# Expert SwiGLU tiles: the last 512 inner columns first, the first 1024 in one pass, and the down product in that order

**Trace summary.** One profiled execution on the slowest core, in us unless ns is written; L12 is line 12 of the kernel. 1 busy time (PEld: TensorE's weight loads), 2 busy tenths in 40 slices (PEclk: granted clock), 3 DMA queues, 4 the chain that ended last, 5 costly groups with the idle time before them and its releaser, 6 DMA issues.

```text
span 1586.4 us, 19893 instructions
## 1 busy us (share of the span) xinstructions
PE 1453.5 (92%) x7153; PEld 1167.5 (74%) x7153; DVE 1096.4 (69%) x1423; ACT 769.4 (48%) x795; POOL 38.0 (2%) x61
## 2 busy tenths in 40 slices
PE   3999975999999978999999769999999999999996
PEld 1784344899999966677887547787877877877874
DVE  1689864333434368787888648787787887887786
ACT  1420252331322245555555236676676676675663
POOL 1000000000000011000000010000000000000000
PEclk7999988899999989899999969999999999999998
DMA  9789941313433223222122206797887987977982
GB/s 343 277 326 334 356 160 51 134 57 130 159 132 126 81 81 115 74 62 78 63 103 92 69 27 250 277 348 276 303 329 275 321 293 285 365 275 271 354 280 86
DMA packets 136277, 318.02 MB, mean 200 GB/s; under 512 B 5951, under 2 KB 42119, under 8 KB 130087
## 3 DMA queue, kind: packets, MB, share of 16 engines
q1 hardware_dynamic: 132992, 310.14, 55.0%
q0 software_dynamic: 2384, 5.54, 1.1%
q10 hardware_dynamic: 855, 1.74, 0.3%
HBM read 315.63 MB, written 1.77 MB: 200 GB/s over the span
## 4 chain that ended last, share of the span: by engine, by line
PE 83%; DVE 8%; ACT 5%; issue 3%; DMA 1%; ACTq 0%; DVEq 0%
PE ps L247 22%; PE ps L249 22%; PE ps L248 22%; PE ps L1333 3%; PE ps L1655 3%; PE ps L1287 3%; DVE wl L231 2%; PE ps L1540 2%; ACT wh L225 1%; DMA vec<-in_conv_dw 1%; PE ps L1571 1%; PE ps L1544 1%; DVE x L329 1%; DVE yacc L1216 1%; DVE xn L328 1%
## 5 line engine op out<-in xcount | busy, mean ns | idle before, releaser
L231 DVE TENSOR_TENSOR wl<-raw,wh 128x2048 fp32r<-128x2048 f32 x253 | 575.3, 2288 | 157.6 <-ACT wh L225 157.2
L225 ACT ACTIVATE wh<-raw 128x2048 fp32r<-128x2048 f32 x253 | 483.6, 1916 | 282.2 <-PE ps L249 259.4
L247 PE MATMUL ps<-wh,xgh 128*128 128x512 f32 x480 | 193.5, 403 | 10.2 <-DVE yacc L1216 5.1
L249 PE MATMUL ps<-wh,xgl 128*128 128x512 f32 x480 | 190.3, 396 | 0.0
L248 PE MATMUL ps<-wl,xgh 128*128 128x512 f32 x480 | 190.2, 396 | 0.0
L247 PE MATMUL ps<-hTh,wh 128*128 128x384 f32 x480 | 164.6, 343 | 0.5 <-ACT hf L288 0.4
L248 PE MATMUL ps<-hTl,wh 128*128 128x384 f32 x480 | 163.3, 340 | 0.0
L249 PE MATMUL ps<-hTh,wl 128*128 128x384 f32 x480 | 163.2, 340 | 0.0
L247 PEld LDWEIGHTS ps<-wh,xgh 128*128 128x128 f32 x480 | 90.4, 188 | 35.9 <-issue 8.1
L249 PEld LDWEIGHTS ps<-wh,xgl 128*128 128x128 f32 x480 | 90.4, 188 | 21.9
L248 PEld LDWEIGHTS ps<-wl,xgh 128*128 128x128 f32 x480 | 90.5, 189 | 20.3
(11 more groups left out here) (287 smaller groups left out, 2336.1 us busy)
## 6 DMA issues: line engine op xcount, KB each, us to landing
raw<-in_moe_w SPq DMA_DIRECT2D x180, 1024.0 KB, 5.7
raw<-in_ada_w SPq DMA_DIRECT2D x48, 1024.0 KB, 7.2
raw<-in_ffn_w SPq DMA_DIRECT2D x33, 1024.0 KB, 5.7
raw<-in_conv_pw SPq DMA_DIRECT2D x12, 1024.0 KB, 9.2
raw<-in_mla_wo SPq DMA_DIRECT2D x8, 1024.0 KB, 4.9
raw<-in_mla_wuq SPq DMA_DIRECT2D x8, 768.0 KB, 4.7
gate<-gates_dram POOLq DMA_DIRECT2D x8, 512.0 KB, 4.8
raw<-in_mla_wukv SPq DMA_DIRECT2D x8, 512.0 KB, 3.7
```

The source lines that it names most:

```text
L225: act.activation(wh[:, split_no(s) % HL, :], raw[:, s % RAW, :], ACT.Copy).then_inc(hi_made, 1)
L231: eng.tensor_tensor(wl[:, split_no(s) % HL, :], raw[:, s % RAW, :], wh[:, split_no(s) % HL, :], ALU.subtract).then_inc(lo_made, 1)
L247: nc.tensor.matmul(out_, sh, mh, start=start, stop=False)
L249: return nc.tensor.matmul(out_, sl, mh, start=False, stop=stop)
```

**Starting point.**

| | us |
|---|---|
| median of three runs | 1588.62 (1585.98 to 1590.49) |
| the profiled execution, its own time | 1588.19 |
| its span | 1586.4 |
| PE busy | 1453.5 (92%) |
| DVE busy | 1096.4 (69%) |
| ACT busy | 769.4 (48%) |

**Task.**

```
def swiglu(t, w1, w3, w2):
    return (jax.nn.silu(t @ w1) * (t @ w3)) @ w2

def moe_swiglu(h, w_router, w1, w3, w2):
    ...
    for e in range(N_EXPERTS):
        out = out + gates[:, e:e + 1] * swiglu(t, w1[e], w3[e], w2[e])
```

**Patch.** The chunks of a tile come in another order. Group 2 (inner columns 1024 to 1535) is first, chunks 0 to 3 into banks 4 and 5. Groups 0 and 1 are done together in chunks 4 to 11: four chunks of w1 and then four of w3, each with two rows of 1024 columns per partition (4 KB in place of 2 KB), into banks 0 to 3. The SiLU of the two is one instruction of 1024 columns after chunk 7; their two products come after chunk 11, and both turns after chunk 12. The down product begins with the inner rows of group 2 (`DOWN`). The selection matrix is turned in bank 5 in place of 4, and the waits of TensorE for `y_added` stand at chunks 4, 8 and 12 in place of 0, 4 and 12.

```diff
+    DOWN = (8, 10, 0, 2, 4, 6)
+    ORDER = (2, 0, 1)
...
-             ("ms", [P, 512], F32), ...
+             ("ms", [P, 1024], F32), ...
...
             def load_tile(t, e):
...
+                for i in range(4):
+                    w = (ew1, ew3)[i // 2]
+                    load(sp, MOE + i, w[:, e, 4 * (i % 2):4 * (i % 2) + 4, 1024:FE], as_rows(512, 4), (t, TILE_CH))
+                for i in range(8):
+                    w = (ew1, ew3)[i // 4]
+                    load(sp, MOE + 4 + i, w[:, e, 2 * (i % 4):2 * (i % 4) + 2, 0:1024], as_rows(1024, 2), (t, TILE_CH))
                 for i in range(6):
-                    load(sp, MOE + 4 * NG + i, ew2[:, e, 2 * i:2 * i + 2, :], as_rows(D, 2), (t, TILE_CH))
+                    f = DOWN[i]
+                    load(sp, MOE + 4 * NG + i, ew2[:, e, f:f + 2, :], as_rows(D, 2), (t, TILE_CH))
...
# ScalarE
                 for k in range(14 + 1):
-                    if k in (1, 5, 9):
-                        g = k // 4
-                        act.wait_ge(chunk_used, at(MOE + k + 1, L))
-                        act.wait_ge(sem("hm_made"), at(g + 1, (t, 3)))
-                        act.activation(ms[:, :], ps[:, 2 * (g % 2), :], ACT.Silu).then_inc(sem("ms_made"), 1)
-                    if k in (5, 9, 13):
-                        g = k // 4 - 1
-                        act.wait_ge(sem("hm_turned"), at(g + 1, (t, 3)))
-                        act.activation(hgh[:, 4 * g:4 * g + 4, :].rearrange("p a b -> p (a b)"), ps[:, 5 - g % 2, :],
-                                       ACT.Copy).then_inc(sem("hg_hi"), 1)
+                    if k == 1:
+                        act.wait_ge(chunk_used, at(MOE + 2, L))
+                        act.wait_ge(sem("hm_made"), at(1, (t, 3)))
+                        act.activation(ms[:, 0:512], ps[:, 4, :], ACT.Silu).then_inc(sem("ms_made"), 1)
+                    if k == 6:
+                        hidden_hi(0)
+                    if k == 7:
+                        act.wait_ge(chunk_used, at(MOE + 8, L))
+                        act.wait_ge(sem("hm_made"), at(2, (t, 3)))
+                        act.activation(ms[:, :], ps[:, 0:2, :].rearrange("p a b -> p (a b)"), ACT.Silu).then_inc(sem("ms_made"), 1)
+                    if k == 13:
+                        hidden_hi(1)
+                        hidden_hi(2)
                     make_hi(act, MOE + k + 3, L)
...
# VectorE
+                def product(i):
+
+                    g = ORDER[i]
+                    dve.wait_ge(sem("ms_made"), at((1, 2, 2)[i], (t, 2)))
+                    dve.wait_ge(chunk_used, at(MOE + (4, 12, 12)[i], L))
+                    if i == 2:
+                        dve.wait_ge(sem("hm_turned"), at(1, (t, 3)))
+                    o = (0, 0, 512)[i]
+                    dve.tensor_tensor(hm[:, i % 2, :], ps[:, (5, 2, 3)[i], :], ms[:, o:o + 512], ALU.mult).then_inc(sem("hm_made"), 1)
...
                 for k in range(1, 15):
-                    if k in (3, 7, 11):
...
-                    if k in (5, 9, 13):
...
+                    if k == 3:
+                        product(0)
+                    if k == 6:
+                        hidden_lo(0)
+                    if k == 11:
+                        product(1)
+                        product(2)
+                    if k == 13:
+                        hidden_lo(1)
+                        hidden_lo(2)
                     make_lo(dve, MOE + k + 3, L)
...
# TensorE
                 for k in range(TILE_CH):
                     s = MOE + k
                     wait_parts(pe, s, L)
-                    if k in (0, 4):
-                        pe.wait_ge(sem("y_added"), at(k // 4 + 1, (t, 3)))
-                    if k == 8:
-                        pe.wait_ge(sem("hm_made"), at(2, (t, 3)))
-                    if k == 12:
-                        pe.wait_ge(sem("y_added"), at(3, (t, 3)))
-                    if k >= 12 and k % 2 == 0:
+                    if k == 2:
+                        pe.wait_ge(sem("selT_made"), at(1, (t, 1)))
+                    if k in (4, 8, 12):
+                        pe.wait_ge(sem("y_added"), at(k // 4, (t, 3)))
+                    if k in (12, 14, 16):
                         pe.wait_ge(sem("hg_lo"), at((k - 12) // 2 + 1, (t, 3)))
...
-                    if k in (5, 9, 13):
-                        turn(k // 4 - 1)
+                    if k == 5:
+                        turn(0)
+                    if k == 12:
+                        turn(1)
+                        turn(2)
```

More of the change, by code:

```diff
@@ L98, in hybrid_conv_mla_diffusion_step @@
     TILE_CH = 6 * NG
-    MOEX = MOE + TILE_CH * NE
+    DOWN = (8, 10, 0, 2, 4, 6)
+    ORDER = (2, 0, 1)
     ctx = ExitStack()
@@ L159, in hybrid_conv_mla_diffusion_step @@
             [("yh", [P, D], F32R), ("yl", [P, D], F32R), ("sel", [P, TC, P], F32), ("selT", [P, T], F32R),
-             ("ms", [P, 512], F32), ("R", [P, TC, NT], F32), ("G", [P, TC, NT + 1], F32),
+             ("ms", [P, 1024], F32), ("R", [P, TC, NT], F32), ("G", [P, TC, NT + 1], F32),
              ("rt", [P, 12, TC, NE], F32), ("jt", [P, 12, NE], F32), ("tab", [1, 16], I32),
@@ L209, in load @@
                 sp.wait_ge(lo_made, at(split_no(s - RAW) + 1, loop))
+            if s == MOE + 4:
+                sp.sem_inc(sem("tile_loads"), 1)
             sp.dma_start(view(raw[:, s % RAW, :]), src).then_inc(raw_in[s % RAW], 16)
@@ L754, in tile, with hidden_hi @@
                 make_hi(act, MOE + 2, L)
-                for k in range(14 + 1):
-                    if k in (1, 5, 9):
-                        g = k // 4
-                        act.wait_ge(chunk_used, at(MOE + k + 1, L))
-                        act.wait_ge(sem("hm_made"), at(g + 1, (t, 3)))
-                        act.activation(ms[:, :], ps[:, 2 * (g % 2), :], ACT.Silu).then_inc(sem("ms_made"), 1)
-                    if k in (5, 9, 13):
-                        g = k // 4 - 1
-                        act.wait_ge(sem("hm_turned"), at(g + 1, (t, 3)))
-                        act.activation(hgh[:, 4 * g:4 * g + 4, :].rearrange("p a b -> p (a b)"), ps[:, 5 - g % 2, :],
-                                       ACT.Copy).then_inc(sem("hg_hi"), 1)
+                def hidden_hi(i):
+                    g = ORDER[i]
+                    act.wait_ge(sem("hm_turned"), at(i + 1, (t, 3)))
+                    act.activation(hgh[:, 4 * g:4 * g + 4, :].rearrange("p a b -> p (a b)"), ps[:, (4, 5, 4)[i], :],
+                                   ACT.Copy).then_inc(sem("hg_hi"), 1)
+                for k in range(14 + 1):
+                    if k == 1:
[11 more added lines that the diff above has]
+                        hidden_hi(2)
                     make_hi(act, MOE + k + 3, L)
@@ L768, in tile @@
                         act.wait_ge(sem("sel_turned"), at(1, (t, 1)))
-                        act.activation(selT[:, :], ps[:, 4, 0:T], ACT.Copy).then_inc(sem("selT_made"), 1)
+                        act.activation(selT[:, :], ps[:, 5, 0:T], ACT.Copy).then_inc(sem("selT_made"), 1)
                 if ahead:
@@ L1230, in tile, with hidden_lo @@
                 add_scattered(2, tt, at(3, (t, 3)))
-                for k in range(1, 15):
-                    if k in (3, 7, 11):
[L1233 to L1236, removed]
-                    if k in (5, 9, 13):
[L1238 to L1242, removed]
+                def product(i):
+                    g = ORDER[i]
+                    dve.wait_ge(sem("ms_made"), at((1, 2, 2)[i], (t, 2)))
[4 more added lines that the diff above has]
+                    dve.tensor_tensor(hm[:, i % 2, :], ps[:, (5, 2, 3)[i], :], ms[:, o:o + 512], ALU.mult).then_inc(sem("hm_made"), 1)
+                def hidden_lo(i):
+                    g = ORDER[i]
+                    dve.wait_ge(sem("hg_hi"), at(i + 1, (t, 3)))
+                    dve.tensor_tensor(hgl[:, 4 * g:4 * g + 4, :].rearrange("p a b -> p (a b)"), ps[:, (4, 5, 4)[i], :],
+                                      hgh[:, 4 * g:4 * g + 4, :].rearrange("p a b -> p (a b)"),
+                                      ALU.subtract).then_inc(sem("hg_lo"), 1)
+                for k in range(1, 15):
+                    if k == 3:
[8 more added lines that the diff above has]
+                        hidden_lo(2)
                     make_lo(dve, MOE + k + 3, L)
@@ L1661, in tile, with turn, up @@
                 for c in range(TC):
-                    last = pe.transpose(ps[:, 4, c * P:(c + 1) * P], sel[:, c, :], ident[:, :])
+                    last = pe.transpose(ps[:, 5, c * P:(c + 1) * P], sel[:, c, :], ident[:, :])
                 last.then_inc(sem("sel_turned"), 1)
[L1665 to L1670, removed]
+                def turn(i):
+                    pe.wait_ge(sem("hm_made"), at(i + 2, (t, 3)))
+                    if i == 2:
                         pe.wait_ge(sem("hg_lo"), at(1, (t, 3)))
-                    for i in range(4):
```

(34 more changed lines are left out.)

**Forecast.** The prediction took TensorE to bound the expert stage. Over ten tiles, a new 1.4 us stall less 0.5 us won at chunk 0 gave 10 x (1.4 - 0.5) = 9 us slower, so 1597 us, range 1590 to 1604.

**Effect.** Slower: a run takes 0.68% more time than it did.

The changed kernel takes 1599.6 us (median of four runs, 1599.08 to 1600.27), against 1589.41 us before on the same chip: a ratio of 1.0068, 95% interval 1.0051 to 1.0086. It is slower by about 10 us.

What follows compares the result with a forecast made beforehand.

Steps and rivals of the forecast that it cites:

- TensorE bounds the stage: Expert stage: TensorE is busy 60.80 us of a 62 us period, the matmul count unchanged; at most about 10 us to win.
- DMA and the 4 KB rows buy nothing: Expert stage: DMA bounds nothing there, so the longer 4 KB rows were to gain nothing.
- The stall at chunk 14: Down product, each tile: TensorE waits about 1.4 us for a piece of the first 1024 columns, where it waited none before.
- The walk from the end of chunk 10: Timing one tile from chunk 10's end: VectorE has the piece's low part at 10.7 us, TensorE needs it at 9.2.
- The gain at chunk 0: Start of each tile: chunk 0 no longer waits for the scattered sums in `yacc`, winning 0.5 us a tile.
- The wait at chunk 4 for its low part: Chunk 4 of each tile: the wait stays, as ScalarE and VectorE do the same before it; about 0.5 us a tile.
- the SiLU of 1024 columns: ScalarE, before chunk 10: the 1024-wide instruction should just fit.
- The other outcome named beforehand: TensorE reaches chunk 14 after the piece is ready, waits for `yacc` and at chunk 4 shrink: about 1581 us; faster given 0.12.

**Why the prediction was right.**

The forecast was 1597 us, slower by 9 us; measured were 1599.6 us, slower by 10.2 us (1.0068 of before, 1.0051 to 1.0086).

**The main cause** of the slowdown is VectorE's order in the down product. The two pieces of the first 1024 columns become ready together, after chunk 11, and VectorE then does two products, two low parts of 2.2 us each and only then the split that TensorE needs for chunk 14. With this split moved ahead of chunk 15's low part, on VectorE alone and nothing else changed, the kernel took 1583.72 us: 16 us less, and 0.9958 of before (0.9944 to 0.9971). With the same move on ScalarE alone it took 1619.08 us, so a late high part is not the cause; with both moves it took 1583.25 us. A tile's period went from 62.94 us to 61.28 with the move on VectorE, the 1.66 us of the stall. In the trace of the changed kernel the pieces' high parts were complete by 1252.2 us, and VectorE took up the split at 1253.57, after chunk 15's low part. The Trainium skill, "Perfetto Trace Analysis", section "Tensor Engine Instruction (MATMUL, LD_WEIGHTS)", says that ScalarE and VectorE are strict first-in first-out queues; the trace agrees, with the ready split left for 1.3 us behind the part ahead of it.

**TensorE bounds the stage, and the matmuls stay the same.** This held: the same x480 and x240 matmuls of the experts, at the same mean time within 1%, with TensorE busy 60.80 us of 62 before and 59.84 after.

**DMA and the 4 KB rows buy nothing.** TensorE waits for no DMA in the stage in either trace. The weights' queue moved its bytes in 112,512 packets in place of 132,992, and its share of the 16 engines' time went from 55.0% to 54.3%; neither stood in TensorE's way. With the split moved a period is 0.70 us shorter than before the change, and the wait gone at chunk 0 accounts for 0.71, so nothing is left for the longer rows to have won.

**The stall at chunk 14.** The walk from the end of chunk 10 put the split's end at 10.7 us and TensorE's arrival at 9.2. These two are 1.5 us apart; the forecast wrote about 1.4 and added up with that. In the trace, with chunk 10 ending near 1243.5 us, the split ends near 1254.25 (10.75) and TensorE is done with chunk 13 near 1252.8 (9.3). So the mechanism came at the place and the time forecast, in each of the ten tiles.

**The gain at chunk 0.** The wait for `yacc`, 0.5 us in each of ten tiles, is gone. Put back alone it cost 6.5 us (1606.07 against 1599.6 us), 0.72 us a tile.

**What was off in size.** Both terms were too small by 0.2 to 0.3 us a tile. The 0.5 us at chunk 0 was a recorded wait, and recorded waits are too short here: a matmul is shown for 0.40 us while the next starts after 0.23, and the wait is counted only from the end shown. By distances between starts that wait cost 0.71 us. The Trainium skill, "Perfetto Trace Analysis", section "Tensor Engine Instruction (MATMUL, LD_WEIGHTS)", says that the end of a matmul is an estimate of the profiler; the trace agrees in so far as the 0.40 us shown are longer than the 0.23 between starts. The stall was walked from starts and not read from a record, so its 1.4 us only happens to equal the recorded 1.43; by starts it costs 1.67. What the walk left out is 0.15 us from the split's end to TensorE's next matmul and 0.08 us lost at the one after it. The two errors nearly cancel, 0.96 us a tile against the 0.9 of the forecast, so that the sum came out closer than its terms is luck. The stall's true size also explains why taking it away won 16 us and not 14.

**What stayed as forecast.** The wait at chunk 4 for its low part is 5.1 us in both traces, and the SiLU of 1024 columns leaves no wait at chunk 10: it did just fit (in the tile shown, that chunk's low part ended near 1240.5 us and TensorE began it at 1240.64). The other outcome named beforehand, about 1581 us if the piece were ready in time, did not come to pass with the change as it stands; it is close to the 1583.72 us of the moved split, though there the wait at chunk 4 stayed as it was.

**Left open.** The profiled execution after reaches the expert stage 2.5 us later (first copy of a tile at 956.0 us against 953.5). The change touches nothing there, and with the split moved on VectorE the stage began at 953.8 us. From 600 to 660 us TensorE was busy 48.95 us in all three, at a mean granted clock of 0.89 before, 0.80 after and 0.89 with the moved split, and in the three other runs of this document 0.80, with the stage beginning at 955.5 to 957.2 us. So the difference goes with the granted clock and not with the change; what set the clock there is open.

**What to carry to other kernels.**

When steps are merged into wider ones, their results come in a bunch, and the engine that follows in order has more work between the event and the first result that the bottleneck needs. Write down for each item on that engine by when it is needed, and put the one needed first ahead: here a 0.7 us split behind a 2.2 us part that was needed a chunk later turned a gain of 7 us into a loss of 10. A walk along one tile with the measured durations, a few additions, put the split's end and TensorE's arrival here within a tenth of a microsecond, and the stall between them within 0.2. Count in it from start to start, and not by recorded waits.

**What the runs showed of the hardware.**

A wait of TensorE of 2.36 us between stretches of back-to-back matmuls was enough, in some tiles, for its granted clock to fall from 1.00 to 0.50 (2.4 to 1.2 GHz) for about 3 us; with waits of 1.43 us at the same place every window of 64 us up to 1536 us shows 1.00. With the ScalarE move alone the wait was 2.27 to 2.36 us in every tile, yet six of nine periods took 65.3 to 65.6 us and three 64.0, so the fall costs about 1.5 us and comes with some waits and not with others of the same length. Two matmuls at either level, from the tile whose clock fell, start 0.43 us apart at half clock and 0.23 at full:

```profile
1133.72 0.63 PE L250 MATMUL ps<-wh,hgh 128*128 128x512 f32 x1
1134.15 0.63 PE L251 MATMUL ps<-wl,hgh 128*128 128x512 f32 x1
...
1136.59 0.39 PE L251 MATMUL ps<-wl,hgh 128*128 128x512 f32 x1
1136.82 0.39 PE L252 MATMUL ps<-wh,hgl 128*128 128x512 f32 x1
```

The Trainium skill, "TensorE: Matmul & The Clock Gate", section "What's actually happening", gives two states of the clock, half and full; the windows agree, with 0.50 and 1.00 and one mixed slice of 0.79 at the change.
